# Key/value products of the first stage in plain fp32, VectorE's share of the modulation reduced, GpSimd left out

## What was changed

In the first stage the products of keys and values take the raw fp32 weights and the fp32 hidden state, one product in place of three fp32r passes. So these weights are not split; they land in eight slots of their own, which later hold the high parts. GpSimd does nothing there: VectorE applies the norm to x and makes the low part of the hidden state (which later stages need). TensorE multiplies one modulation piece of each group (four of the first) by silu(c) itself, into the same PSUM columns as the sum over partitions. The branch in which ScalarE scales pieces is there, but its list is empty. The products for the forget logits run one group later, and the last of them behind the stage. The ring of twelve now holds only the other pieces.

```diff
@@ -75,6 +75,9 @@
 KV_K = UW // P
 PASS_US = 0.213
 GROUPS = KT // 2
+DIRECT = {0: (0, 2, 4, 6), 1: (0,)} | {g: (3,) for g in range(2, GROUPS)}
+SCALED = {}
+NORMED = ((0, 1, 2, 3, 4, 5), (6, 7), (8, 9), (10, 11), (12, 13), (14, 15), (), ())
 ROW_PARTS = (slice(0, 64), slice(64, OWN))
 
 
@@ -97,9 +100,8 @@
     for g in range(GROUPS):
         for q in range(PIECES):
             stream.append(("ada", g, q))
-            ready = (1, 4) if g > 1 else (4, 6)
-            if g and q in ready:
-                stream.append(("kv0", g - 1, ready.index(q)))
+            if g and q in (0, 3):
+                stream.append(("kv0", g - 1, (0, 3).index(q)))
     stream += [("kv0", GROUPS - 1, i) for i in range(2)]
     first = len(stream)
     gates = iter([("gate", k, half) for k in range(KT) for half in range(D // UW)])
@@ -164,7 +166,10 @@
         return m
 
 
-    n = first + 1
+    n = first + 3
+    pe(n, 0.5, "forget_last")
+    at("dve", n + 1, "forget_added")
+    n += 2
     pe(n, 1, "turn", "f", 0)
     at("dve", n + 1, "forget_z")
...
@@ -362,7 +387,9 @@
         w_at = room(4 * RING * UW)
         w_raw = place("w_raw", [P, RING, UW], w_at)
         w_lo = place("w_lo", [P, RING, UW], w_at, F32R)
-        w_hi = sb("w_hi", [P, PARTS, UW], F32R)
+        parts_at = room(4 * PARTS * UW)
+        w_hi = place("w_hi", [P, PARTS, UW], parts_at, F32R)
+        w_kv = place("w_kv", [P, PARTS, UW], parts_at)
...
             def load_piece(n):
-                src = a["w_kv0"][KV0_PIECES.index(n)] if n in KV0_PIECES else a["w"][n - len([m for m in KV0_PIECES if m < n])]
-                sp.dma_start(w_raw[:, n % RING, 0:width(n)], src).then_inc(slot_landed(n)[0], 16)
+                if n in KV0_PIECES:
+                    if SPLIT[n] >= PARTS:
+                        sp.wait_ge(w_used, SPLIT[n] - PARTS + 1)
+                    sp.dma_start(w_kv[:, kv0_at(n), 0:KV0_W], a["w_kv0"][KV0_PIECES.index(n)]).then_inc(kv0_landed[kv0_at(n)], 16)
+                    return
+                if RAW[n] >= RING:
+                    wait_used(RAW_PIECES[RAW[n] - RING])
+                sp.dma_start(w_raw[:, RAW[n] % RING], a["w"][RAW[n]]).then_inc(slot_landed(n)[0], 16)
 
             def wait_used(n):
 
                 kind, *arg = STREAM[n]
                 if kind == "ada":
                     g, q = arg
-                    sp.wait_ge(ada_step, KT * g + CK * (q + 1))
+                    if (g, q) in ADA_DIRECT:
+                        sp.wait_ge(ada_direct, ADA_DIRECT.index((g, q)) + 1)
+                    else:
+                        sp.wait_ge(ada_step, ada_steps(g, q))
...
@@ -635,36 +670,6 @@
                                pattern=[[-1, P]], channel_multiplier=1).then_inc(masks_ready, 1)
             pool.affine_select(out=causal[:], in_=causal[:], compare_op=ALU.is_ge, fill=MASKED, base=0,
                                pattern=[[-1, P]], channel_multiplier=1).then_inc(masks_ready, 1)
-
-            def x_normed(k):
-
-                pool.tensor_tensor(x_t[:, k], x_t[:, k], rstd_x[:], ALU.mult).then_inc(xn_ready, 1)
-
-
-            pool.wait_ge(rstdx_ready, 1)
-            for k in range(4):
-                x_normed(k)
-            def weights_low(k):
-
-                n = WHERE["kv0", k // 2, k % 2]
-                pool.wait_ge(hi_ready, SPLIT[n] + 1)
-                pool.tensor_tensor(w_lo[:, n % RING, 0:KV0_W], w_raw[:, n % RING, 0:KV0_W], w_hi[:, SPLIT[n] % PARTS, 0:KV0_W].bitcast(F32),
-                                   ALU.subtract).then_inc(kv0_lo_ready, 1)
-
-            def hidden_low(k):
-                pool.wait_ge(h_hi_ready, k + 1)
-                pool.tensor_tensor(h_lo[:, k], x_t[:, k], h_hi[:, k].bitcast(F32), ALU.subtract).then_inc(h_lo_ready, 1)
-
-            for g in range(GROUPS):
-                weights_low(2 * g)
-                if g < GROUPS - 1:
-                    hidden_low(2 * g)
-                    hidden_low(2 * g + 1)
-                if 2 * g + 4 < KT:
-                    x_normed(2 * g + 4)
-                weights_low(2 * g + 1)
-                if 2 * g + 4 < KT:
-                    x_normed(2 * g + 5)
...
-            for g in range(GROUPS):
-                hi(WHERE["kv0", g, 0])
-                act.wait_ge(mod_ready, g + 1)
-                for k in (2 * g, 2 * g + 1):
-                    act.wait_ge(xn_ready, k + 1)
-                    for slots, shift in ((slice(0, SHARED), shift_s), (slice(SHARED, WIN), shift_c)):
-                        act.activation(x_t[:, k, slots], x_t[:, k, slots], ACT.Identity, scale=scale_c[:, k:k + 1], bias=shift[:, k:k + 1]).then_inc(h_ready, 1)
-                    act.wait_ge(h_ready, 2 * k + 2)
-                    act.activation(h_hi[:, k], x_t[:, k], ACT.Copy).then_inc(h_hi_ready, 1)
-                hi(WHERE["kv0", g, 1])
...
+            def hidden(k):
+
+                act.wait_ge(mod_ready, k // 2 + 1)
+                act.wait_ge(xn_ready, k + 1)
+                for slots, shift in ((slice(0, SHARED), shift_s), (slice(SHARED, WIN), shift_c)):
+                    act.activation(x_t[:, k, slots], x_t[:, k, slots], ACT.Identity, scale=scale_c[:, k:k + 1], bias=shift[:, k:k + 1]).then_inc(h_ready, 1)
+
+            def hidden_high(k):
+
+                act.wait_ge(h_ready, 2 * k + 2)
+                act.activation(h_hi[:, k], x_t[:, k], ACT.Copy).then_inc(h_hi_ready, 1)
+
+            for g in range(1, GROUPS + 1):
+                scaled(g, 1)
...
@@ -858,9 +884,9 @@
 
             def lo(n):
 
-                s, w = SPLIT[n], width(n)
-                dve.wait_ge(hi_ready, s + 1)
-                dve.tensor_tensor(w_lo[:, n % RING, 0:w], w_raw[:, n % RING, 0:w], w_hi[:, s % PARTS, 0:w].bitcast(F32), ALU.subtract).then_inc(lo_ready, 1)
+                s = SPLIT[n]
+                dve.wait_ge(hi_ready, s - KT + 1)
+                dve.tensor_tensor(w_lo[:, RAW[n] % RING], w_raw[:, RAW[n] % RING], w_hi[:, s % PARTS].bitcast(F32), ALU.subtract).then_inc(lo_ready, 1)
...
             def ada(g, q):
 
-                n = WHERE["ada", g, q]
+                if (g, q) in ADA_DIRECT:
+                    return
+                n, first = WHERE["ada", g, q], not added[g]
+                before, acc_g = ada_steps(g, q - 1), ada_acc[:, g % 2]
+                added[g].append(q)
+                if (g, q) in ADA_SCALED:
+                    dve.wait_ge(ada_scaled, CK * (ADA_SCALED.index((g, q)) + 1))
+                    dve.wait_ge(ada_step, before)
+                    dst = acc_g.rearrange("p i c -> p (i c)")
+                    dve.tensor_tensor(dst, dst, w_raw[:, RAW[n] % RING], ALU.add).then_inc(ada_step, 1)
+                    return
                 dve.wait_ge(*slot_landed(n))
                 for kk in range(CK):
                     k = CK * q + kk
-                    dst, w = ada_acc[:, g % 2, k % 2], w_raw[:, n % RING, CW * kk:CW * (kk + 1)]
-                    if k < 2:
+                    dst, w = acc_g[:, kk], w_raw[:, RAW[n] % RING, CW * kk:CW * (kk + 1)]
+                    if first:
+                        if g >= 2 and kk == 0:
+                            dve.wait_ge(mod_cols, g - 1)
                         ins = dve.tensor_scalar(dst, w, c_silu[:, k:k + 1], None, ALU.mult)
                     else:
-                        dve.wait_ge(ada_step, KT * g + k - 1)
+                        after_scaled = (g, q - 1) in ADA_SCALED
+                        dve.wait_ge(ada_step, before if after_scaled else before - 1 + kk)
                         ins = dve.scalar_tensor_tensor(out=dst, in0=w, scalar=c_silu[:, k:k + 1], in1=dst, op0=ALU.mult, op1=ALU.add)
                     ins.then_inc(ada_step, 1)
+
+            def x_normed(k):
+
+                dve.wait_ge(rstdx_ready, 1)
+                dve.tensor_tensor(x_t[:, k], x_t[:, k], rstd_x[:], ALU.mult).then_inc(xn_ready, 1)
+
+            def hidden_low(k):
+
+                dve.wait_ge(h_hi_ready, k + 1)
+                dve.wait_ge(w_used, multiplied(KV0_PIECES[k]))
+                dve.tensor_tensor(h_lo[:, k], x_t[:, k], h_hi[:, k].bitcast(F32), ALU.subtract).then_inc(h_lo_ready, 1)
...
-            for g in range(GROUPS):
+            for q in range(4):
+                ada(0, q)
+            dve.wait_ge(rms_root, 1)
+            dve.reciprocal(rstd_x[:], rstd_x[:]).then_inc(rstdx_ready, 1)
+            for k in NORMED[0][:2]:
+                x_normed(k)
+            for q in range(4, PIECES):
+                ada(0, q)
+            for k in NORMED[0][2:]:
+                x_normed(k)
+            for g in range(1, GROUPS):
                 for q in range(PIECES):
                     ada(g, q)
-                    if g == 0 and q == 4:
-                        dve.wait_ge(rms_root, 1)
-                        dve.reciprocal(rstd_x[:], rstd_x[:]).then_inc(rstdx_ready, 1)
-                    if g == 0 and q == 6:
+                    if g == 1 and q == 1:
+                        mods(0)
+                    if g == 1 and q == 2:
```

(208 more changed lines are left out.)

## The computation

```python
def _layer(x, c, k_cache, v_cache, logf_cache, conv_buf,
           w_ada, b_ada, norm_g, w_in, b_f, q_g, k_g,
           conv_w, conv_b, ln_g, ln_b, w_oa, w_ob, w_out):
    B, T, _ = x.shape
    mod = jnp.einsum('bd,de->be', jax.nn.silu(c), w_ada) + b_ada
    shift, scale, gate = jnp.split(mod, 3, axis=-1)
    h = _rmsnorm(x, norm_g) * (1 + scale[:, None]) + shift[:, None]
    z = jnp.einsum('btd,de->bte', h, w_in)
    q, k, v, f_logit, g_a, glu_in, g_b, m_a, m_b = jnp.split(z, _split_points(), axis=-1)
    ...
```

## The kernel as it stood

| | before |
|---|---|
| time, median of 3 runs (lowest to highest) | 703.88 us (701.08 to 708.42) |
| the profiled execution's own time | 698.03 us |
| its span | 696.3 us |
| busy TensorE, VectorE, ScalarE, GpSimd | 86%, 84%, 53%, 35% |
| weight pieces in_w, in_w_kv | 322 of 512 KB, 16 of 448 KB |
| DMA traffic | 193.08 MB, mean 277 GB/s |

### Its profile

The page is one execution under the profiler, slowest core; times in us unless marked ns, Lnnn a source line. Parts: engine busy times, 40 slices in busy tenths (PEclk is TensorE's granted clock), DMA queues, the critical chain, the costliest instruction groups (busy, mean ns, idle before and its releaser), DMA issues. The chain is left out here.

```text
span 696.3 us, 7897 instructions; the slowest of 8 cores (678.2 to 696.3 us)
## 1 busy us (share of the span) xinstructions
PE 600.7 (86%) x2758; PEld 425.6 (61%) x2758; DVE 586.4 (84%) x614; ACT 372.0 (53%) x443; POOL 244.2 (35%) x185
## 2 busy tenths in 40 slices
PE   6126966988899899898897899899999999889997
PEld 4025855776766677666665677566667556446664
DVE  3998999999669979769989688977796798589996
ACT  4321222222675754827454465837576896376764
POOL 2154676464200000059999002999920000000000
PEclk9656998788999999999999999999999999979999
DMA  8995697497999899879854999945899999999994
GB/s 249 324 331 177 197 318 276 154 292 230 325 323 321 245 321 302 295 209 296 318 202 171 283 285 314 317 160 193 285 311 320 308 335 331 235 361 337 331 339 174
DMA packets 56733, 193.08 MB, mean 277 GB/s; under 512 B 9913, under 2 KB 10297, under 8 KB 56034
## 3 DMA queue, kind: packets, MB, share of 16 engines
q1 hardware_dynamic: 56694, 192.58, 85.2%
HBM read 191.22 MB, written 1.34 MB: 277 GB/s over the span
## 5 line engine op out<-in xcount | busy, mean ns | idle before, releaser
L695 ACT ACTIVATE w_hi<-w_raw 128x1024 fp32r<-128x1024 f32 (+1 forms) x242 | 246.2, 1047 | 196.4 <-DMA w_raw<-in_w 96.8
L863 DVE TENSOR_TENSOR w_lo<-w_raw,w_hi 128x1024 fp32r<-128x1024 f32 x226 | 287.3, 1303 | 68.6 <-ACT w_hi L695 67.6
L678 POOL TENSOR_TENSOR taps<-ext,conv_w 128x296 f32<-128x296 f32 x62 | 75.1, 1213 | 168.4 <-DVE ext L1023 163.8
L890 DVE SCALAR_TENSOR_TENSOR ada_acc<-w_raw,c_silu,ada_acc 128x512 f32<-128x512 f32 x112 | 124.1, 1169 | 1.8 <-DMA w_raw<-in_w 1.7
L1395 PE MATMUL ps<-w_hi,h_hi 128*74 128x512 f32 (+1 forms) x288 | 115.8, 402 | 2.6 <-DVE w_lo L863 2.6
L1395 PE MATMUL ps<-w_hi,h_lo 128*74 128x512 f32 (+1 forms) x288 | 113.4, 394 | 0.0
L1395 PE MATMUL ps<-w_lo,h_hi 128*74 128x512 f32 (+1 forms) x288 | 113.4, 394 | 0.0
L684 POOL TENSOR_TENSOR acc<-taps,acc 128x296 f32<-128x296 f32 x58 | 76.4, 1318 | 0.0
L1220 PE MATMUL ps<-h_hi,w_hi 128*128 128x512 f32 x112 | 50.6, 452 | 12.0 <-POOL h_lo L656 9.0
L1395 PEld LDWEIGHTS ps<-w_hi,h_hi 128*74 128x74 f32 (+1 forms) x288 | 43.3, 150 | 25.5 <-DVE w_lo L863 3.9
L1395 PEld LDWEIGHTS ps<-w_lo,h_hi 128*74 128x74 f32 (+1 forms) x288 | 43.1, 150 | 23.8 <-issue 0.2
(11 more groups left out here) (194 smaller groups left out, 873.3 us busy)
## 6 DMA issues: line engine op xcount, KB each, us to landing
w_raw<-in_w SPq DMA_DIRECT2D x322, 512.0 KB, 7.8
w_raw<-in_w_kv SPq DMA_DIRECT2D x16, 448.0 KB, 9.5
past_v<-in_past_v SPq DMA_DIRECT2D x8, 576.0 KB, 8.4
x_t<-in_x SPq DMA_DIRECT2D x4, 1024.0 KB, 11.0
past_k<-in_past_k SPq DMA_DIRECT2D x8, 512.0 KB, 7.2
b_gate<-in_b_gate SPq DMA_DIRECT2D x1, 512.0 KB
x_own<-in_x_own SPq DMA_DIRECT2D x1, 512.0 KB
out_y<-y_out SPq DMA_DIRECT2D x4, 128.0 KB
```

What stands on the lines that cost most here:

```text
L678: pool.tensor_tensor(taps[:, w % 2], ext[:, four, w:w + OWN], conv_w[:, four, w:w + 1].broadcast_to([P, HC, OWN]), ALU.mult).then_inc(conv ...
L695: act.activation(w_hi[:, s % PARTS, 0:w], w_raw[:, n % RING, 0:w], ACT.Copy).then_inc(hi_ready, 1)
L863: dve.tensor_tensor(w_lo[:, n % RING, 0:w], w_raw[:, n % RING, 0:w], w_hi[:, s % PARTS, 0:w].bitcast(F32), ALU.subtract).then_inc(lo_ready, 1)
L890: ins = dve.scalar_tensor_tensor(out=dst, in0=w, scalar=c_silu[:, k:k + 1], in1=dst, op0=ALU.mult, op1=ALU.add)
```

## A guess before measuring

The prediction took TensorE to bound the first stage in VectorE's place: seven shorter periods give 24 us, less about 2.5 at the last group and 5 at the start, some 16 us. Forecast 688 us, 8 in 10 between 675 and 699.

## Measured

The edit cost 3.3% of the run time.

| | before | after |
|---|---|---|
| time, median of 4 runs (lowest to highest) | 702.48 us (699.41 to 708.42) | 726.51 us (721.37 to 731.24) |
| the profiled execution's own time | 698.03 us | 721.37 us |
| its span | 696.3 us | 719.7 us |
| busy TensorE, VectorE, ScalarE, GpSimd | 86%, 84%, 53%, 35% | 92%, 75%, 50%, 23% |
| DMA traffic | 193.08 MB, 277 GB/s | 193.09 MB, 268 GB/s |

The change makes the kernel slower: ratio 1.033, 95% interval 1.0203 to 1.0457.

What follows compares the result with a forecast made beforehand.

Steps and rivals of the forecast that it cites:

- VectorE as the old limit, and GpSimd as what slowed it: First stage: VectorE sets the end, busy 19.90 of 20 us; its multiply-add takes 1.27 us beside GpSimd, 0.70 later.
- TensorE as the new limit with a period of 16.9 us per group: First stage after the change: TensorE needs 16.9 us per group, VectorE 13.7, transfers 15.6; the period is some 3.4 us shorter.
- the 0.86 us of an fp32 product: First stage: each group gives TensorE fourteen fp32 products at 0.86 us each, 12.0 us.
- The prediction's other side: First stage: at a mean TensorE clock of 0.75 a group takes 22.5 us, the kernel 726 us; chance of slower 0.08.
- Nothing of the later stages changes: Behind the first stage: the chain runs through TensorE, which starts earlier, so the gain of some 16 us stays.
- The sum itself: Whole kernel: 24 us from seven periods, less about 2.5 (last group) and 5 (start), leaves some 16 us; forecast 688 us.

## Looking back

### Why the prediction was wrong

The main cause of the measured outcome is TensorE's granted clock. With the real weights multiplied in plain fp32 without a break, at least two cores run most of the first stage, and on to about 240 us, at 0.81 of the clock, and the kernel's time is that of the slowest core. On one chip the change took 724.3 us (median) in the executions with such cores and 700.4 us in the one without; with zeros in place of the key/value weights and everything else the same, 700.3 us (median of the ten of eleven executions without such cores). That is 24 us; the kernel before took 703.0 us there. With the last forget logits moved back into the first stage, another chip showed 716.1 us with such cores (median of seven) against 687.1 us without (one execution), 29 us. On that chip the kernel before took 704.47 us.

- VectorE as the old limit, and GpSimd as what slowed it: right. The multiply-add fell from 1.27 to about 0.7 us, and VectorE now waits for TensorE.
- TensorE as the new limit with a period of 16.9 us per group: right where the clock is full, 16.5 us. The forecast used the 0.86 us of an fp32 product from a late stretch at the full clock for all cores. This is the first step that failed: on the slowest core the same group takes 20.0 us, hardly less than the 20.29 us of before. So the stage gains nothing there: the last key/value product starts 9.4 us later than before (200.4 against 191.0 us), and the pieces behind the stage run at the low clock too. The prediction's other side (slower, a chance of 0.08) named a clock below 1.0, a mean of 0.75 from windows in which TensorE was busy for only 2 to 15 of 20 us; what came was another thing, 0.81 held while it was busy all the time. That its 726 us met the measured 726.5 is partly chance: it had a group at 22.5 us, and no loss behind the stage.
- "Nothing of the later stages changes": this step failed too. On the cores at the full clock the last key/value product starts 14.7 us earlier (forecast 16), and the core ends as late as before (682.3 against 682.2 us). The change moves the last forget logits behind the fourth piece of the next stage. ScalarE's squares of the first keys wait for them, with the weight pieces queued behind them, and a later copy of values comes five pieces later; TensorE stands still for 6.8 and 6.9 us. With these logits put back into the first stage the time falls by 12.3 us on the chip that ran both (728.4 to 716.1 us, at the low clock), and by 14.0 us where the key/value weights are zeros (695.1 to 681.1 us, no core at the low clock).
- The sum itself: with both losses away, logits back and no core at the low clock, one execution took 687.1 us beside 704.47 us before; the forecast was 688. Together its terms came out; what it left out was 24 to 29 us of clock and 12 to 14 us behind the stage, about the 38 us between 688 and 726.5.

### What to carry to other kernels

Making TensorE the limit makes its clock the limit: price its work also at the lowest clock that some core could be granted under load, since a time over eight cores is that of the worst one, and a sum from rows at the full clock is a best case. Look at clock and span of every core before reading a single trace, and set variants side by side on one chip, in several executions; measured on different chips, 726 us for the change against 690 us with the logits put back laid nearly the whole loss on the moved logits; side by side they were worth 12 us. When work is moved over a stage's border, follow each in-order queue behind it: what waits for the moved work, and which pieces stand behind that wait.

### What the runs showed of the hardware

A third level of the granted clock, 0.81, appears beside 0.5 and 1.0. In the first profile it begins on cores 2 and 3 alone, after some 26 us of unbroken fp32 products at 1.0, and holds for about 160 us. Three executions of the change were profiled, and all show it. By the cores' mean clocks, two, four or six cores were low in an execution of the change, always in neighbouring pairs (0 and 1; 2 and 3; 4 and 5; 6 and 7), and 17 of 18 executions had such a pair. How often depends on the numbers: 1 of 21 executions with zero weights had one. Of those with four fp32r passes of the hidden state 7 of 21 were slow, each with all four cores of a die low; these were not profiled. The low clock is not the change's alone: the kernel before had two or four cores at 0.833 to 0.890 in 5 of 49 executions (711.7 to 720.8 us). On one chip the real weights in fp32, with the logits put back, met 0.81 only for some 4 to 15 us at a time, so chips differ, or their condition at the time does. Why pairs of cores are hit stays open.

The Trainium skill's page "TensorE: Matmul & The Clock Gate", section "Part 1: The HAM clock gate", warns of a current limit that takes a whole die to 13/16 of the clock (1.95 GHz) under dense products of several of its cores, and says that it depends on the data and that all-zero operands don't bring it. The 0.81 and the zeros agree with that (0.81 in the rows; with one operand zero, ten of eleven executions without a low core). The whole die does not: in the first profile of the change two cores of a die stand at 0.81 while the other two keep 1.0 in the stage (cores 2 and 3 end at 716.6 and 719.7 us, cores 0 and 1 at 682.3 and 697.4 us), and the measurement decides. No run here shows that current is the reason.
